# A paged attention loop in a decoder layer: the next head's scores and exponentials moved ahead of this head's values and of the sample's transposes

## The chip, the cores and the metric

The kernel runs on 1 core of one Trainium2 chip. A core has TensorE (PE in the profile; PEld is its weight load), VectorE (DVE), ScalarE (ACT), GpSimd (POOL) and SyncE (SP), each with an instruction stream of its own that runs in order; they wait for one another through semaphores. POOL and SP issue the transfers of this stretch. The metric is device time in microseconds (us) from start to end of one execution; 0.2% of it, about 4.8 us, is the smallest change that is told from none here.

## What is computed

One decoder layer for a prompt of 512 tokens and a sample group of 8 sequences with 4 new tokens each. The change touches the attention of the mixer, which has two halves:

```
# prompt, 8 heads, 512 x 512, causal
s = (einsum('bqhr,bkr->bhqk', qa, kv_c) + einsum('bqhd,bkd->bhqk', qp, k_pe)) * MLA_SCALE
p = softmax(where(causal, s, -inf)); o = p @ values
# sample, 8 sequences, 2048 cached positions in 16 pages of 128, plus 4 new ones
s_past = q_abs @ past_c + q_pe @ past_pe;  s_new = q_abs @ kv_c + q_pe @ k_pe
p = softmax(where(visible, concat(s_past, s_new) * MLA_SCALE, -inf))
o = p[:past] @ past_c + p[past:] @ kv_c
```

Most large products are made in three passes of the form high x high, high x low, low x high, where each fp32 operand is split into a rounded part (made by a copy to fp32r, here called high) and the remainder (a subtraction, called low).

## The kernel before

The layer is one long program per engine, each written out by hand, so the order of the work on an engine is the order of its text. About 450 us in, after the projections, comes the attention loop. It makes 8 turns (`attend_turn`, a loop of three times two and two more written out). Turn h finishes **prompt head h** and **sample sequence h**, and prepares number h + 1 of each.

On TensorE a turn is (lines of the profile in brackets):

1. ten transposes of the head's normalised probabilities `PR` into PSUM banks 0 to 3 [L2274], and the spread of the sample's maxima, `gather_max` [L2265];
2. the head's values, from the split probabilities `PTH` and split values `VH`, into bank 6 [L2285];
3. the scores of head h + 1, `head_scores`, into banks 0 to 3 [L2237 for the main part, L2240 for the rotary part];
4. the transposes of the sample's probabilities `S` into bank 5, and their sum [L2295 to L2297];
5. the sample's values, from the loaded tile `page_rows` (`NAT`) into bank 7 [L2303, L2305]; their end is the semaphore `pvs`;
6. `page_scores(h + 1)`: the next sequence's scores from the loaded tile `page_cols` (`KT`) into bank 4 [L2253, L2256]; their end is the semaphore `kt_used`;
7. two small products that lay out the sample's result [L2312].

ScalarE copies the transposes out as the high part [L824], takes the sample's exponentials (`sample_exp`, L803 to L805), copies the next values' high part [L828], copies the sample's transposes out [L831, L832], and only then takes the exponentials of head h + 1 (`head_exp`, L795) and makes the high parts of head h + 2 (`stage_hi`, four copies, L812 to L815). VectorE makes the low parts (L1485 for the probabilities, `stage_lo` for queries and keys, L1467 to L1471, L1499 for the values), writes the head's output [L1496] and adds its squares [L1504, L1505], adds the causal mask to the scores and takes their maxima (`head_bias`, L1419 to L1424), normalises (L1456 to L1459), and does the sample's small steps.

The page tiles have one buffer each. SP waits for `kt_used` and then issues 16 transfers of 192 KB for `page_cols` [L463]; POOL waits for `pvs` and issues 16 of 128 KB for `page_rows` [L589]. TensorE waits for all 16 before steps 5 and 6.

Ahead of the loop VectorE splits head 0 (`stage_q`, `stage_k`, L1386 to L1398) and then copies the sample's queries out of PSUM (`q_abs_sample`, L1441). ScalarE waits for that copy before it converts two weight units [L632], POOL makes their low parts [L572], and SP waits for those to issue the second half of the first `page_cols` load.

Of the kernel before, what the change touches and what calls it, by code (L numbers as in the profile page):

```python
# [25 lines left out]
P = 128  # L26
# [116 lines left out]
def trunk(nc, w_stream, x_t, mem_t, gains, consts, w_sp_t, w_sp_4, b_sp, w_uk_t, w_uv_p, pool_t, pool_n,  # L143
          pages, mem_k_t, mem_v_p, y_t, kv_t, pe_t, mk_t, mv_p, cv_t, x_keep, h_keep, h_sums):
    with ExitStack() as ctx:
# [88 lines left out]
        PEH = place("k_rope_split", [P, NP], F32R, TB + 58880)  # L234
# [10 lines left out]
        QRH = place("q_rope_head_split", [P, 2, NP], F32R, TB + 16384)  # L245
# [101 lines left out]
        stack, group = C[:, C_STACK:C_STACK + 128], C[:, C_GROUP:C_GROUP + 4]  # L347
        def first_bank(g):

            return 6 if g == 2 else 2 * (g % 2)  # L350

        P_AT = (0, 128, 384, 768)

# [261 lines left out]
        def _(act):  # L615
# [174 lines left out]
            def head_exp(h):  # L790

                act.wait_ge(nb, h + 1)
                for qb in range(4):
                    n = (qb + 1) * 128
                    last = nc.scalar.activation(PR[:, P_AT[qb]:P_AT[qb] + n], PSUM[:, qb, 0:n], ACT.Exp,  # L795
# [12 lines left out]
            def stage_hi(h, pair, hp):  # L808

                r, o = slice(ROPE * hp, ROPE * hp + ROPE), slice(ROPE - ROPE * hp, P - ROPE * hp)  # L810
                sr = Q[r, bass.ds(pair + 8, 1), 0:NP]
                nc.scalar.activation(QH[:, 0:1, :], Q[:, bass.ds(h, 1), 0:NP], ACT.Copy)  # L812
                nc.scalar.activation(KH[:, 0:1, :], KK[:, bass.ds(h, 1), :], ACT.Copy)
                nc.scalar.activation(QRH[o, 0:1, :], sr, ACT.Copy)
                nc.scalar.activation(QRH[r, 0:1, :], sr, ACT.Copy).then_inc(qk_hi, 1)  # L815

            def attend_turn(i, hp, left):

                h = i * 2 + hp
                for kb in range(4):  # L820
                    w = NP - 128 * kb
                    act.wait_ge(pt, h * 4 + (kb + 1))
                    lo = 0 if kb < 3 else 128
                    nc.scalar.copy(PTH[kb][:, 0, lo:lo + w], PSUM[:, kb, 128 * kb:NP]).then_inc(pt_hi, 1)  # L824
# [5 lines left out]
                act.wait_ge(s_t, h + 1)  # L830
                nc.scalar.copy(PST[:, :, :], PSUM[:, 5, :].rearrange("p (g q) -> p g q", g=QUART))  # L831
                nc.scalar.copy(PNT[0:NS, :], PSUM[0:NS, 7, 256:256 + NS]).then_inc(pst, 1)  # L832
                if left > 0:
                    head_exp(h + 1)
                if left > 1:
                    stage_hi(h + 2, i + 1, hp)
# [311 lines left out]
        def _(dve):  # L1148
# [142 lines left out]
            proj_lo(7, PEH[ROPE:P, :], Z[ROPE:P, Z_PE, 0:NP], PEH[ROPE:P, :])  # L1291
# [27 lines left out]
            nc.vector.tensor_copy(MVO[:, :, :], PSUM[:, 2:4, :]).then_inc(t_out, 1)  # L1319

# [61 lines left out]
            def stage_q(h, pair, hp, link):  # L1382
# [29 lines left out]
            causal = C[:, C_CAUSAL:C_CAUSAL + 128]  # L1412
# [13 lines left out]
            def sample_part_max(b):  # L1426
# [4 lines left out]
                step(tt(SNW[:, :], PSUM[0:NS, 5, 0:NS], C[0:NS, bass.ds(b * NS + C_NEW, NS)], ALU.add))  # L1431
# [30 lines left out]
            def stage_lo(h, pair, hp):  # L1462
# [5 lines left out]
                for half in (o, r):  # L1468
                    last = tt(QRH[half, 1:2, :], sr, QRH[r, 0:1, :].bitcast(F32), ALU.subtract)
                last.then_inc(stg_q, 1)  # L1470
                tt(KH[:, 1:2, :], KK[:, bass.ds(h, 1), :], KH[:, 0:1, :].bitcast(F32), ALU.subtract).then_inc(stg_k, 1)  # L1471

            normalise(0)
            sample_part_max(0)
# [1225 lines left out]
```

## Time and profile before

| | us |
|---|---|
| median of 3 runs | 2411.22 |
| lowest, highest | 2409.64, 2413.49 |
| the profiled execution | 2412.32 |
| its span, from first to last instruction | 2410.7 |
| attention loop, from the first `page_scores` to the last `page_rows` product | 470.5 to 626.3 |
| busy over the whole span: PE, PEld, DVE, ACT, POOL | 93%, 90%, 75%, 41%, 17% |

Busy shares are over the whole kernel, most of which is the squared-ReLU MLP. The attention loop is 6% of the span, and it has to be read from the timeline of that stretch. A row of the timeline gives the start, the length, the engine, the line and the operation; in brackets behind it stands how long the engine had been idle before it, and which instruction or transfer ended that. The granted clock is a share of TensorE's full speed.

### The profile page before, as it was taken

How to read it: one execution, taken by the hardware profiler on the slowest of the kernel's cores; microseconds unless marked ns; L12 is line 12 of the kernel's file. 1: busy time of each engine (PE TensorE's matmuls, PEld its weight loads, DVE VectorE, ACT ScalarE, POOL GpSimd, SP SyncE). 2: the span in 40 equal slices, each digit the busy share in tenths (PEclk: the TensorE clock that was granted, in tenths of full speed). 3: DMA queues.
4: the chain of work that ended last, by engine and by line, in shares of the span. 5: the costliest groups of instructions: out<-in, count | busy, mean ns of one | idle time of the engine just before them, and what ended most of it. 6: DMA issues, size and time to landing. Idle time of an engine off the chain costs nothing.

```text
span 2410.7 us, 46184 instructions
## 1 busy us (share of the span) xinstructions
PE 2248.6 (93%) x17495; PEld 2180.0 (90%) x17495; DVE 1801.5 (75%) x2855; ACT 994.8 (41%) x1482; POOL 417.4 (17%) x298
## 2 busy tenths in 40 slices
PE   7999998677799997999999999999899999999996
PEld 7999987555699997999999999999899999999995
DVE  5332267676543445999999999999998888989987
ACT  5222242244311233544444444444544544445543
POOL 2434353344144431310000000000000000000000
PEclk9999999899899999999999999999999999999998
DMA  6222243477432223434444444445756566666653
GB/s 241 88 86 88 95 138 106 133 260 266 173 107 87 87 97 141 153 126 160 151 160 151 155 141 149 160 151 200 215 161 164 175 172 179 174 177 176 164 128 120
DMA packets 108233, 364.84 MB, mean 151 GB/s; under 512 B 14449, under 2 KB 30866, under 8 KB 106706
## 3 DMA queue, kind: packets, MB, share of 16 engines
q1 hardware_dynamic: 92880, 307.60, 37.8%
q0 software_dynamic: 11472, 37.40, 7.6%
q10 hardware_dynamic: 3762, 18.21, 2.0%
q8 instruction: 80, 1.31, 0.2%
q14 instruction: 39, 0.32, 0.0%
HBM read 299.44 MB, written 63.71 MB: 151 GB/s over the span
## 4 chain that ended last, share of the span: by engine, by line
PE 56%; issue 25%; POOL 10%; DVE 6%; DMA 2%; SPq 1%; ACT 1%; POOLq 0%; DVEq 0%; ACTq 0%
PE psum L2471 26%; PE psum L2518 26%; POOL hl L572 9%; DMA page_rows<-in_pool_n 1%; DMA page_cols<-in_pool_t 1%; PE psum L2026 1%; PE psum L2303 1%; SPq L463 1%; PE psum L2200 1%; PE psum L2253 0%; DVE x_out L2013 0%; DVE square L1213 0%; PE psum L2559 0%; DVE up_units L1752 0%; DVE rstd_x L1181 0%
## 5 line engine op out<-in xcount | busy, mean ns | idle before, releaser
L2026 PE MATMUL psum<-xg,hl 128*128 128x272 f32 x4128 | 529.8, 291 | 31.6 <-DVE xg L1176 20.3
L2026 PEld LDWEIGHTS psum<-xg,hl 128*128 128x128 f32 x4128 | 526.0, 191 | 34.4 <-POOL hl L572 21.2
L1006 ACT CAST hl_blocks<-up_units 128x768 fp32r<-128x768 f32 x248 | 207.3, 836 | 588.5 <-PE psum L2518 315.8
L572 POOL TENSOR_TENSOR hl<-raw,hl 128x1024 fp32r<-128x1024 f32 x128 | 315.6, 2467 | 562.3 <-ACT hl L632 467.9
L2471 PE MATMUL psum<-x_terms,hl_blocks 128*128 128x272 f32 x1890 | 266.9, 288 | 0.5 <-DVE hl_blocks L1761 0.5
L1761 DVE TENSOR_TENSOR hl_blocks<-up_units,hl_blocks 128x768 fp32r<-128x768 f32 x248 | 236.7, 955 | 26.5 <-ACT hl_blocks L1006 26.4
L2471 PEld LDWEIGHTS psum<-x_terms,hl_blocks 128*128 128x128 f32 x1890 | 248.8, 188 | 0.7 <-DVE hl_blocks L1761 0.7
L632 ACT CAST hl<-raw 128x1024 fp32r<-128x1024 f32 x100 | 104.5, 1047 | 351.1 <-PE psum L2026 270.9
L605 POOL DMA_DIRECT2D x_keep<-down_out x31 | 26.5, 853 | 1209.9 <-DVE down_out L1944 1209.9
L2518 PE MATMUL psum<-hidden_terms,hl_blocks 128*128 128x272 f32 x1536 | 217.0, 289 | 9.1 <-DVE hidden_terms L1827 3.4
L2518 PEld LDWEIGHTS psum<-hidden_terms,hl_blocks 128*128 128x128 f32 x1536 | 201.8, 189 | 11.6 <-DVE down_out L1931 3.6
L2471 PE MATMUL psum<-x_terms,hl 128*128 128x272 f32 x1440 | 190.0, 287 | 0.0
L2471 PEld LDWEIGHTS psum<-x_terms,hl 128*128 128x128 f32 x1440 | 184.1, 188 | 0.0
L1752 DVE TENSOR_TENSOR up_units<-up_units 128x512 f32<-128x512 f32 x248 | 171.6, 692 | 8.5
L1768 DVE TENSOR_TENSOR hl_sums<-up_units,hl_sums 128x1024 fp32r<-128x1024 f32 x124 | 151.7, 1224 | 13.6 <-ACT hl_sums L1012 13.6
L2471 PE MATMUL psum<-x_terms,hl_sums 128*128 128x272 f32 x1080 | 160.0, 288 | 1.8 <-DVE hidden_out L1739 1.8
L2518 PE MATMUL psum<-hidden_sums,hl_sums 128*128 128x272 f32 x1152 | 157.9, 290 | 1.2 <-DVE half_sum L1790 1.2
L2518 PE MATMUL psum<-hidden_sums,hl 128*128 128x272 f32 x1152 | 156.7, 289 | 0.4 <-DVE half_sum L1790 0.4
L1768 DVE TENSOR_TENSOR hl<-up_units,hl 128x1024 fp32r<-128x1024 f32 x124 | 151.5, 1221 | 2.2 <-ACT hl L1012 2.2
L2518 PEld LDWEIGHTS psum<-hidden_sums,hl_sums 128*128 128x128 f32 x1152 | 150.3, 189 | 2.1 <-DVE half_sum L1790 2.1
L2518 PEld LDWEIGHTS psum<-hidden_sums,hl 128*128 128x128 f32 x1152 | 149.6, 189 | 0.6 <-DVE half_sum L1790 0.6
L1012 ACT CAST hl_sums<-up_units 128x1024 fp32r<-128x1024 f32 x124 | 129.9, 1048 | 42.0 <-DVE up_units L1756 39.8
(339 smaller groups left out, 3458.5 us busy)
## 6 DMA issues: line engine op xcount, KB each, us to landing
up_units<-in_w_stream SPq DMA_DIRECT2D x248, 512.0 KB, 3.7
raw<-in_w_stream SPq DMA_DIRECT2D x128, 512.0 KB, 3.5
page_cols<-in_pool_t SPq DMA_DIRECT2D x128, 192.0 KB, 5.8
h_keep<-hidden_out SPq DMA_DIRECT2D x32, 544.0 KB, 2.7
h_sums<-hidden_sums_out SPq DMA_DIRECT2D x32, 544.0 KB, 3.0
hidden_sums_raw<-h_sums SPq DMA_DIRECT2D x32, 544.0 KB, 5.3
x_keep<-down_out POOLq DMA_DIRECT2D x31, 544.0 KB, 6.0
page_rows<-in_pool_n POOLq DMA_DIRECT2D x128, 128.0 KB, 4.1
```

Of the source, the lines that this page charges most:

```text
L463: sp.dma_start(KT[q][:, g, :], pool_t[bass.ds(pages_of[QUART * q + g], 1), :, :] .rearrange("a p n -> (a p) n")).then_inc(ld_kt[q], 16)
L572: nc.gpsimd.tensor_tensor(HL[s % 2][:, 1, :, :], RAW[:, s, :, :], HL[s % 2][:, 0, :, :].bitcast(F32), ALU.subtract).then_inc(w_lo, 1)
L605: pool.dma_start(x_keep[:, 2 * o:2 * o + 2, :], CST[r % 2][:, :, :], accum_op=ALU.add)\
L632: nc.scalar.copy(HL[n % 2][:, 0, :, :], RAW[:, n % 4, :, :]).then_inc(w_hi, 1)
L1006: nc.scalar.copy(HLA[r % 2][:, 0, :, :], UW[:, r % 4, 2:8, :]).then_inc(u_hi, 1)
L1012: nc.scalar.copy(HLU[s][:, 0, :, :], UW[:, 4 + s, :, :]).then_inc(w_hi, 1)
L1752: tt(d[:, 2:6, :].rearrange("p (a m) n -> p a (m n)", a=2), both[:, :, 0:256], w[:, 2:4, :].rearrange("p (a m) n -> p a (m n)", a=1).to_br ...
L1761: tt(HLA[r % 2][:, 1, :, :], UW[:, r % 4, 2:8, :], HLA[r % 2][:, 0, :, :].bitcast(F32), ALU.subtract)\
L1768: tt(HLU[s][:, 1, :, :], UW[:, 4 + s, :, :], HLU[s][:, 0, :, :].bitcast(F32), ALU.subtract)\
L2026: last = mm(PSUM[:, s + half, 0:HALF], HL[slot][:, wp, blk, :], src[:, xp, k, HALF * half:HALF * (half + 1)], start=start and n == 0, stop ...
L2471: last = mm(PSUM[:, TERM_BANK[term], 0:HALF], w, x_term(i, term, xp), start=u == 0 and q == 0 and n3 == 0, stop=u == 3 and q == 1 and n3 == 2)
L2518: last = mm(PSUM[:, TERM_BANK[term], 0:HALF], w, h_term(p % 8, term, xp), start=p == pairs[0] and n3 == 0, stop=p == pairs[-1] and n3 == 2)
```

## The change

The scores of a head move from PSUM banks 0 to 3 into banks 0 to 2 (`SCORE_AT`), the transposes of the probabilities into banks 3, 5 and 6 (`TRANS_AT`), and the sample's transposes into bank 4. So scores of head h + 1 and transposes of head h lie side by side. The rotary part of the scores gets a different form: the query's high part in one half of the partitions and its low part in the other, against two tiles of the key (`PEH`, now only its high part, and the new `PEL`), which takes one copy and one subtraction less per head. The causal mask is added by TensorE (a product of the identity with the mask, for each of the four blocks) in place of VectorE's L1419. ScalarE now writes the head's output and squares it; VectorE adds the square at the end of the turn.

```diff
+        Q_ORDER = (0, 2, 3, 1)
+        SCORE_AT = ((1, 0), (2, 0), (1, 128), (0, 0))
+        TRANS_AT = ((3, 0), (5, 0), (6, 0), (6, 256))
...
             def stage_hi(h, pair, hp):
...
-                nc.scalar.activation(QRH[o, 0:1, :], sr, ACT.Copy)
-                nc.scalar.activation(QRH[r, 0:1, :], sr, ACT.Copy).then_inc(qk_hi, 1)
+                nc.scalar.activation(one(QRH[r, :]), Q[r, bass.ds(pair + 8, 1), 0:NP], ACT.Copy).then_inc(qk_hi, 1)
...
                 sample_exp(h)
+                if left > 1:
+                    act.wait_ge(sc, h * 4 + 24)
+                    stage_hi(h + 2, i + 1, hp)
                 if left > 0:
-                    act.wait_ge(pv, h + 1)
+                    head_exp(h + 1)
+                act.wait_ge(s_t, h + 1)
+                nc.scalar.copy(PST[:, :, :], PSUM[:, 4, :].rearrange("p (g q) -> p g q", g=QUART))
+                nc.scalar.copy(PNT[0:NS, :], PSUM[0:NS, 7, 256:256 + NS]).then_inc(pst, 1)
+                act.wait_ge(pv, h + 1)
+                nc.scalar.activation(Q[:, bass.ds(h, 1), 0:NP], PSUM[:, 6:7, :], ACT.Copy)
+                nc.scalar.activation(TMP[1][:, 0:NP], PSUM[:, 6, :], ACT.Square).then_inc(h_out, 1)
...
             def stage_q(h, pair, hp, link):
...
-                ts(QRH[o, 0:1, :], sr, 1.0, None, ALU.mult)
-                link(ts(QRH[r, 0:1, :], sr, 1.0, None, ALU.mult))
+                link(ts(one(QRH[r, :]), sr, 1.0, None, ALU.mult))
                 tt(QH[:, 1:2, :], sq_, QH[:, 0:1, :].bitcast(F32), ALU.subtract)
-                for half in (o, r):
-                    last = tt(QRH[half, 1:2, :], sr, QRH[r, 0:1, :].bitcast(F32), ALU.subtract)
-                last.then_inc(stg_q, 1)
+                tt(one(QRH[o, :]), sr, one(QRH[r, :]).bitcast(F32), ALU.subtract).then_inc(stg_q, 1)
...
             def head_bias(h):
 
-                dve.wait_ge(sc, h + 17)
-                for qb in range(4):
-                    d = PSUM[:, qb, 128 * qb:128 * qb + 128]
-                    last = tt(d, d, causal, ALU.add)
-                step(last)
-                for qb in range(4):
-                    last = nc.vector.reduce_max(HM[:, qb:qb + 1], PSUM[:, qb, 0:128 * (qb + 1)], AX)
+                for n, qb in enumerate(Q_ORDER):
+                    dve.wait_ge(sc, h * 4 + (17 + max(n, 1)))
+                    last = nc.vector.reduce_max(HM[:, qb:qb + 1], scores(qb, 0, 128 * (qb + 1)), AX)
...
-                for qb in range(4):
+                for n, qb in enumerate(Q_ORDER):
...
+                    for part in (PEH, PEL):
+                        mm(scores(qb, 0, w), QRH[:, 128 * qb:128 * qb + 128], part[:, 0:w], start=False, stop=False)
+                    mm(scores(qb, 128 * qb, 128 * qb + 128), ident, causal, start=False, stop=True).then_inc(sc, 1)
+                    if n == 0 and between is not None:
+                        gather_max(between)
...
+                pe.wait_ge(ex, b + 1)
                 for r in range(RT):
...
+                    if kb == 2:
+                        pe.wait_ge(h_out, h + 1)
...
-                gather_max(h)
-
-                pe.wait_ge(h_out, h + 1)
+
+                if final:
+                    gather_max(h)
+                else:
+                    head_scores(h + 2, h)
+
                 pe.wait_ge(stg_v, h + 1)
+                pe.wait_ge(pt_lo, h * 4 + 5)
                 for kb in range(4):
-                    pe.wait_ge(pt_lo, h * 4 + (kb + 2))
...
-                if not final:
-                    head_scores(1 - hp, h + 2)
-
```

VectorE's turn is reordered to match: probabilities' low parts, the sample's bias, `stage_sample(h + 1)`, `head_bias(h + 1)`, `stage_lo(h + 2)`, `normalise(h + 1)`, the sample's rows, the values' low part, the sample's maxima of h + 1, its result, and last the sum of squares.

TensorE in a turn, from the transposes [L2274] to the end of the next head's scores, before:

```order
L2274 MATMUL psum<-consts_sb,probs 128x128 x10
L2265 MATMUL psum<-sample_quarter_spread,consts_sb 128x4
L2282 ISA
L2285 MATMUL psum<-probs_t_118,v_head_split 128x512 x3
L2282 REGISTER_ALU
L2285 MATMUL psum<-probs_t_119,v_head_split 128x384 x3
L2282 REGISTER_ALU
L2285 MATMUL psum<-probs_t_120,v_head_split 128x256 x3
L2282 REGISTER_ALU
L2285 MATMUL psum<-probs_t_121,v_head_split 128x256 x3
L2232 REGISTER_ALU
L2237 MATMUL psum<-k_head_split,q_head_split 128x256 x3
```

and the last block of scores and what follows it, after:

```order
L2240 MATMUL psum<-k_head_split,q_head_split 128x256 x3
L2243 MATMUL psum<-k_rope_hi,q_rope_head_split 128x256
L2243 MATMUL psum<-k_rope_lo,q_rope_head_split 128x256
L2244 MATMUL psum<-consts_sb 128x128
L2292 ISA
L2296 MATMUL psum<-probs_t_119,v_head_split 128x512 x3
L2296 MATMUL psum<-probs_t_120,v_head_split 128x384 x3
L2296 MATMUL psum<-probs_t_121,v_head_split 128x256 x3
L2296 MATMUL psum<-probs_t_122,v_head_split 128x256 x3
L2303 MATMUL psum<-consts_sb,sample_probs 128x128 x4
```

The values (L2285, now L2296) stood ahead of the next head's scores and now stand behind them; each block of scores ends with the mask product L2244.

ScalarE in a turn, from the sample's exponentials on, before:

```order
L803 ACTIVATE sample_probs,sample_sum<-psum,sample_bias 128x512
L805 ACTIVATE new_probs,sample_sum<-new_scores,sample_bias 32x32
L828 ISA
L828 ACTIVATE v_head_split<-v_heads 128x512
L831 COPY sample_probs_t<-psum 128x512
L832 COPY new_probs_t<-psum 32x32
L792 REGISTER_ALU
L795 ACTIVATE probs,head_sum<-psum,head_bias 128x128
L795 ACTIVATE probs,head_sum<-psum,head_bias 128x256
L795 ACTIVATE probs,head_sum<-psum,head_bias 128x384
L795 ACTIVATE probs,head_sum<-psum,head_bias 128x512
L812 ISA
```

and after, from the staging copies on:

```order
L832 ACTIVATE k_head_split<-k_heads 128x512
L833 ISA
L833 ACTIVATE q_rope_head_split<-q_heads 64x512
L815 ACTIVATE probs,head_sum<-psum,head_bias 128x128
L815 ACTIVATE probs,head_sum<-psum,head_bias 128x256
L815 ACTIVATE probs,head_sum<-psum,head_bias 128x384
L815 ACTIVATE probs,head_sum<-psum,head_bias 128x512
L850 COPY sample_probs_t<-psum 128x512
L851 COPY new_probs_t<-psum 32x32
L853 ISA
L853 ACTIVATE q_heads<-psum 128x512
L854 ACTIVATE square_57<-psum 128x512
```

The copies of the sample's transposes (L831 and L832, now L850 and L851) stood ahead of the four exponentials and now stand behind them and behind the three staging copies.

## Rows read from the trace of the kernel before

**Rows 1.** Timeline of PE: the last page scores of each turn, 8 in all.
```profile
473.60 1.05 PE L2256 MATMUL psum<-page_cols,q_rope_batch 128*32 128x512 f32 x8
489.67 1.42 PE L2256 MATMUL psum<-page_cols,q_rope_batch 128*32 128x512 f32 x8
511.51 1.25 PE L2256 MATMUL psum<-page_cols,q_rope_batch 128*32 128x512 f32 x8
531.05 1.07 PE L2256 MATMUL psum<-page_cols,q_rope_batch 128*32 128x512 f32 x8
549.37 1.07 PE L2256 MATMUL psum<-page_cols,q_rope_batch 128*32 128x512 f32 x8
568.44 1.07 PE L2256 MATMUL psum<-page_cols,q_rope_batch 128*32 128x512 f32 x8
590.00 1.30 PE L2256 MATMUL psum<-page_cols,q_rope_batch 128*32 128x512 f32 x8
609.25 1.07 PE L2256 MATMUL psum<-page_cols,q_rope_batch 128*32 128x512 f32 x8
```
**Rows 2.** Timeline of PE: where page tiles are first used, other turns.
```profile
504.98 3.64 PE L2303 MATMUL psum<-page_rows,sample_probs_t 128*32 128x256 f32 x32 [2.93 <-DMA page_rows<-in_pool_n]
...
529.34 1.92 PE L2253 MATMUL psum<-page_cols,q_abs_batch 128*32 128x512 f32 x16 [0.54 <-DMA page_cols<-in_pool_t]
...
564.11 1.93 PE L2303 MATMUL psum<-page_rows,sample_probs_t 128*32 128x256 f32 x32 [0.82 <-ACT new_probs_t L832]
565.85 0.59 PE L2305 MATMUL psum<-latent_sample_rows,new_probs_t 128*32 128x256 f32 x2
...
583.54 3.64 PE L2303 MATMUL psum<-page_rows,sample_probs_t 128*32 128x256 f32 x32 [3.12 <-DMA page_rows<-in_pool_n]
...
603.67 1.93 PE L2303 MATMUL psum<-page_rows,sample_probs_t 128*32 128x256 f32 x32 [1.34 <-DMA page_rows<-in_pool_n]
```
**Rows 3.** Timeline of PE: turn 3, from its transposes to the next pages.
```profile
532.66 1.29 PE L2274 MATMUL psum<-consts_sb,probs 128*128 128x128 f32 x10
533.78 0.28 PE L2265 MATMUL psum<-sample_quarter_spread,consts_sb 128*128 128x4 f32 x2
534.69 2.21 PE L2285 MATMUL psum<-probs_t,v_head_split 128*128 128x512 f32 x12 [0.62 <-DVE probs_t L1485]
538.69 0.59 PE L2237 MATMUL psum<-k_head_split,q_head_split 128*128 128x256 f32 x3 [1.79 <-DVE k_head_split L1471]
...
541.99 0.60 PE L2295 MATMUL psum<-consts_sb,sample_probs 128*128 128x128 f32 x4
...
544.06 1.94 PE L2303 MATMUL psum<-page_rows,sample_probs_t 128*32 128x256 f32 x32 [1.02 <-DMA page_rows<-in_pool_n]
545.81 0.59 PE L2305 MATMUL psum<-latent_sample_rows,new_probs_t 128*32 128x256 f32 x2
547.66 1.92 PE L2253 MATMUL psum<-page_cols,q_abs_batch 128*32 128x512 f32 x16 [1.26 <-DMA page_cols<-in_pool_t]
```
**Rows 4.** Timeline of ACT: first exponential and first staging copy of turn 3.
```profile
545.04 0.37 ACT L795 ACTIVATE probs<-psum,head_bias 128x128 f32<-128x128 f32 x1 [1.32 <-DVE head_bias L1424]
...
547.07 0.64 ACT L812 ACTIVATE q_head_split<-q_heads 128x512 fp32r x1
```
**Rows 5.** Windows: us, busy and count of PE, PEld, DVE, ACT, POOL; clock, DMA, GB/s.
```profile
540.00:550.00 10.00, 7.72 (x76) 4.55 (x76) 6.14 (x19) 5.09 (x14) 2.77 (x5) 1.00 0.82 279
580.00:590.00 10.00, 6.88 (x53) 3.41 (x56) 4.17 (x16) 5.09 (x14) 1.17 (x2) 0.66 0.50 175
```
**Rows 6.** Timeline of DVE, ACT and PE: from head 0's split to the first pages.
```profile
449.22 0.42 DVE L1388 TENSOR_SCALAR q_rope_head_split<-q_heads 64x512 fp32r<-64x512 f32 x1
450.38 1.38 DVE L1391 TENSOR_TENSOR q_rope_head_split<-q_heads,q_rope_head_split 64x512 fp32r<-64x512 f32 x2
453.98 1.99 ACT L632 CAST hl<-raw 128x1024 fp32r<-128x1024 f32 x2 [19.45 <-DVE q_abs_sample L1441]
...
470.55 3.24 PE L2253 MATMUL psum<-page_cols,q_abs_batch 128*32 128x512 f32 x16 [10.79 <-DMA page_cols<-in_pool_t]
```

More of the change, by code:

```diff
@@ L233, in trunk @@
         KVH = place("latent_split", [P, 2, RT, TOK], F32R, TB + 50176)
-        PEH = place("k_rope_split", [P, NP], F32R, TB + 58880)
+        PEH = place("k_rope_hi", [P, NP], F32R, TB + 58880)
+        PEL = place("k_rope_lo", [P, NP], F32R, TB + 18432)
         VT = place("v_rows", [P, 4, 1024], F32, TB + 55 * T)
@@ L347, in trunk, with one @@
         stack, group = C[:, C_STACK:C_STACK + 128], C[:, C_GROUP:C_GROUP + 4]
+        def one(t):
+            return t.rearrange("p (a n) -> p a n", a=1)
         def first_bank(g):
@@ L352, in trunk, with scores, probs_block @@
         P_AT = (0, 128, 384, 768)
+        Q_ORDER = (0, 2, 3, 1)
+        SCORE_AT = ((1, 0), (2, 0), (1, 128), (0, 0))
+        TRANS_AT = ((3, 0), (5, 0), (6, 0), (6, 256))
+        def scores(qb, first, last):
+            bank, at = SCORE_AT[qb]
+            return PSUM[:, bank, at + first:at + last]
+        def probs_block(kb, first, last):
+            bank, at = TRANS_AT[kb]
+            return PSUM[:, bank, at + first - 128 * kb:at + last - 128 * kb]
+        causal = C[:, C_CAUSAL:C_CAUSAL + 128]
         ld_c, ld_g, ld_m, ld_sp, ld_uk, ld_uv, ld_x2, ld_mk, ld_cv, ld_pg = [
@@ L794, in head_exp @@
                     n = (qb + 1) * 128
[L795 removed]
+                    last = nc.scalar.activation(PR[:, P_AT[qb]:P_AT[qb] + n], scores(qb, 0, n), ACT.Exp,
                                                 bias=HN[:, qb:qb + 1], scale=MLA_SCALE,
@@ L1467, in stage_lo @@
                 tt(QH[:, 1:2, :], Q[:, bass.ds(h, 1), 0:NP], QH[:, 0:1, :].bitcast(F32), ALU.subtract)
-                for half in (o, r):
-                    last = tt(QRH[half, 1:2, :], sr, QRH[r, 0:1, :].bitcast(F32), ALU.subtract)
-                last.then_inc(stg_q, 1)
+                tt(one(QRH[o, :]), sr, one(QRH[r, :]).bitcast(F32), ALU.subtract).then_inc(stg_q, 1)
                 tt(KH[:, 1:2, :], KK[:, bass.ds(h, 1), :], KH[:, 0:1, :].bitcast(F32), ALU.subtract).then_inc(stg_k, 1)
@@ L1505, in attend_turn @@
-                step(tt(ACCA[:, 0:NP], ACCA[:, 0:NP], TMP[1][:, 0:NP], ALU.add))
-                if not last:
+                if left > 0:
+                    stage_sample(h + 1)
                     head_bias(h + 1)
+                if left > 1:
+                    stage_lo(h + 2, i + 1, hp)
+                if left > 0:
+                    normalise(h + 1)
                 dve.wait_ge(pvs, h + 2)
@@ L1512, in attend_turn @@
                 ts(SO[:, :], PSUM[:, 7, 0:256], SR[:, :], None, ALU.mult).then_inc(s_rows, 1)
-                if not last:
-                    normalise(h + 1)
+                if left > 0:
+                    dve.wait_ge(v_hi, h + 1)
+                    tt(VH[:, 1, :, :], VV[:, :, bass.ds((h + 1) * 128, 128)], VH[:, 0, :, :].bitcast(F32), ALU.subtract)\
+                        .then_inc(stg_v, 1)
                     sample_part_max(h + 1)
@@ L2227, in _, with head_scores @@
             pe.wait_ge(t_out, G_KV + 16)
-            def head_scores(hp, h1):
+            def head_scores(h1, between=None):
                 pe.wait_ge(stg_q, h1)
                 pe.wait_ge(stg_k, h1)
-                for qb in range(4):
+                for n, qb in enumerate(Q_ORDER):
                     w = max(256, 128 * (qb + 1))
                     for n3, (qp, kp) in enumerate(PASSES):
-                        mm(PSUM[:, qb, 0:w], QH[:, qp, 128 * qb:128 * qb + 128], KH[:, kp, 0:w], start=n3 == 0,
+                        mm(scores(qb, 0, w), QH[:, qp, 128 * qb:128 * qb + 128], KH[:, kp, 0:w], start=n3 == 0,
                            stop=False)
-                    for part in range(2):
-                        last = mm(PSUM[:, qb, 0:w], QRH[:, part, 128 * qb:128 * qb + 128], PEH[:, 0:w], start=False,
-                                  stop=part == 1)
-                last.then_inc(sc, 1)
+                    for part in (PEH, PEL):
[3 more added lines that the diff above has]
+                        gather_max(between)
             def page_scores(b):
```

69 lines of the change are left out of this document (26 added, 43 removed).

## Prediction

> **What bounds the kernel now.** Only the attention loop and the split just ahead of it change, so I read the timeline of TensorE there first, then the granted clock by windows, then the other engines. The last page scores of each turn [rows 1] mark the turns. Their ends are 474.65, 491.09, 512.76, 532.12, 550.44, 569.51, 591.30 and 610.32 us (start plus length), so the turns that begin with them last 16.4, 21.7, 19.4, 18.3, 19.1, 21.8 and 19.0 us. Turns 1 to 6 sum to 119.2 us; turn 7 has no next head.
>
> What ends last in a turn? In rows 2 and 3 look at the brackets: TensorE stands waiting for `page_rows` or `page_cols`, in each of turns 1 to 6 for at least one of them. The compute engines are named only at 564.11 (and in two other turns), by 0.82 us, which is ScalarE's copy of the sample's transposes. The page tiles have one buffer each, so a load begins only where its tile was last read. From the end of the page scores to the next `page_cols`: 547.66 - 532.12 = 15.5 us, and 529.34 - 512.76 = 16.6 us; these are the ends of four such turns. After the gate the page scores take 550.44 - 547.66 = 2.8 us. So the shortest turn that this load allows is 15.5 + 2.8 = 18.3 to 16.6 + 2.8 = 19.4 us, which is what the four undisturbed turns show. The turn is paced by transfers, not by the order of matmuls.
>
> The two long turns are something else: their `page_rows` products start 13.9 us (504.98 - 491.09) and 14.0 us (583.54 - 569.51) after the turn's begin, behind an idle stretch of 2.93 and 3.12 us, and take 3.64 us in place of 1.93 [rows 2]. In windows, 580 to 590 us has a granted clock of 0.66, a mix of the 2.4 and the 1.2 GHz level, where 540 to 550 has 1.00 [rows 5]. From that start to the turn's end it is 7.8 us, against 2.3 + 2.8 = 5.1 at the high level. Their loads came late because the turn before ended only 3.1 us after its own `page_rows` products (569.51 - 566.44, rows 1 and 2), so that both loads ran side by side nearly from the start. Where that distance was 4.0 us (turn 3: 550.44 - 546.40) or where the turn before was itself slow (turn 6), the rows were there by 12.4 us (603.67 - 591.30); in turn 3 by 11.9.
>
> **The change, part by part.** I call the time from a turn's begin to the point where TensorE could start the `page_rows` products the engines' chain.
>
> *The engines' chain before.* In turn 3, sample's transposes start 541.99 - 532.12 = 9.9 us into the turn, end at 543.04 (544.06 less 1.02), and the copy adds 0.82: 11.7 us [rows 2, 3]. In it TensorE waits 0.62 us for the probabilities' low part and 1.79 for the keys' low part.
>
> *After.* The transposes begin at 0.5 and end at 1.7. The next scores have banks of their own and were split a turn earlier, so both waits go: scores last 541.99 - 538.69 = 3.3 us, plus `gather_max` 0.3 (0.28, rows 3), plus four mask products. A mask product is not in the trace; the nearest row is that same 0.28 us for two instructions of 4 columns; from below it is 0.1 where loads of weights overlap, from above 0.4. I take 0.3, as the row of the same engine and weights size, so 1.2 in all (0.4 to 1.6). Scores end at 1.7 + 3.3 + 0.3 + 1.2 = 6.5 us. The low parts of the probabilities are needed only then; before they were ready 534.69 - 532.12 = 2.6 us in, and VectorE now has one addition of 0.7 ahead of them, so the slack of over 3 us hides it. Values 2.2 (8.7), sample's transposes 1.05 (9.8).
>
> ScalarE is the longer branch. It waits for all scores (6.5), makes three staging copies at 0.64 (8.4), the four exponentials in 547.07 - 545.04 = 2.0 us (10.5) [rows 4], and only then the sample's copies, 0.82 (11.3). Behind ScalarE's new wait stand the exponentials, the copies and the head's output; TensorE waits for the copies. So the chain is 11.3 us against 11.7 in a clean turn: of 2.4 us of waits taken from TensorE, 1.2 goes to mask products and most of the rest to exponentials that now stand ahead of the copy. If mask products cost the bounds, it is 10.5 to 11.7. VectorE loses the mask additions, a subtraction, the squares and the head's copy, and has nothing late: it waits in the turn now.
>
> *What of it reaches the turn.* The rows land 11.9 to 12.4 us in, after 11.3. Then 2.3 us, to about 14.6; `page_cols` lands at 15.5 to 16.6; 2.8 more. A clean turn stays 18.3 to 19.4, middle 18.8. The earlier engines only wait longer.
>
> *The idle stretch.* Before, idle time was spread over four places; now it lies in one, from 9.8 us to the landing at 12.2, 2.4 us, between 1.8 (no fall of the clock behind it in turn 3) and 2.93 (a fall). I expect a fall in about half of these turns. Such a turn is 12.2 + 7.8 = 20.0 us. The Trainium skill, page TensorE: Matmul & The Clock Gate, section "HAM oscillation — how this bites in real kernels", says that a loop whose matmuls are followed by a wait for a transfer can drop to the low clock in every single iteration. This is the rule that speaks against the change; what it would do here is the second rival. The trace agrees in turns 1 and 5 and not in the others.
>
> *Turn by turn.* Turn 0 has its pages loaded; only the chain counts: 16.4 - 0.4, so -0.4 at most; I take -0.3. Turn 1 follows a turn with a short distance (both tiles ready), so its rows land late again: 21.7, as before. Turns 2 to 6: three clean at 18.8, two at 20.0, sum 96.4, against 97.6. The gain there is that turn 4, where the scores ran at the low clock and rows started 13.7 us in (564.11 - 550.44), starts them at 12.2, so turn 5 is not late any more. Sum of turns 1 to 6: 118.1 against 119.2, -1.1 us. Turn 7 waits for its rows, a fixed time after the rows before: 0.
>
> *Ahead of the loop.* Head 0's split loses one copy, 0.42 us, and one subtraction, half of 1.38, 0.69 [rows 6]: 1.1 us. Behind them on VectorE stands the copy of the sample's queries, ScalarE waits for it (453.98), then POOL, then SP's second half of the first pages, and TensorE has waited 10.79 us for them at 470.55. This chain has no slack, so the first turn begins 1.1 us sooner. The new low part `PEL` replaces one of half the partitions and the same length; it moves behind the memory values' copy, where VectorE then waits for a transfer: 0.
>
> Sum: -1.1 - 0.3 - 1.1 = -2.5 us. The profiled execution was 2412.3 and would be 2409.8; it was 1.1 over the median, so the median goes from 2411.2 to **2408.7 us**, within 0.2% (4.8 us), which is about what a measurement can tell here.
>
> **The rivals.**
>
> *Earlier rows (faster).* If TensorE takes the rows at 12 us in every turn, the next load of rows has a head start on the columns, the distance stays at 4 us and no turn is long. Turns 1 to 6 at 18.8 make 112.8, -6.4; with -1.4 from entry and turn 0, -7.8: 2403.4 us. For it speaks that turns 3 and 6 show early rows behind a wide distance; against it that turn 0 leaves a short distance and that the idle stretch is now in one piece. Chance 0.25.
>
> *The clock (slower).* The idle stretch ahead of the rows makes the clock fall in every turn, and a slow turn with both tiles ready ends in a short distance, so the next rows land at 13.9 again. Six turns of 21.7 make 130.2, +11.0; less 1.4, +9.6: 2420.8 us. It decides at a mean turn of 119.2 + 1.4 + 4.8 = 125.4 over 6, 20.9 us; below that the time is not slower. For it: both turns with an idle stretch near 3 us fell. Against it: a fall with rows at 12.2 costs only 1.2 us over a clean turn, since the column load covers the rest. Chance 0.13.
>
> *The copies come late.* The exponentials stand ahead of the sample's copies; if the scores end a microsecond later than I have them, the chain is 12.3 us, and the rows wait on ScalarE. That is at the landing time itself, up to 0.4 us per turn, +2.4 over six, so about -0.1: 2411.1 us. Chance 0.09.
>
> *That it does not do what it says*, the scores still waiting for their split, is not likely: the split of head h + 2 is done within turn h, 4 us before it ends. Its time would be that of before, and it is within the last case.
>
> **How the numbers follow.** Forecast 0.53 (2408.7; its own range 2405 to 2413, from clean turns at 18.3 or 19.4), faster rival 0.25, clock 0.13, late copies 0.09. The range 2403 to 2416 takes in the faster rival and leaves out the far half of the clock. Faster by over 0.2% (below 2406.4): 0.25 and a little of the forecast, 0.27. Slower (above 2416.0): 0.14. Same: 0.59.
>
> **What would show it.** Page scores end 18 to 20 us apart, with TensorE's waits named DMA ahead of L2303 and L2253 positions; the next head's scores start right behind the transposes with no idle; the waits for `k_head_split` and `probs_t` are gone; one idle stretch over 2 us ahead of the rows; first pages near 469.4. If turns fall under 18 us, transfers were not the pace and I am wrong at the root. If ScalarE is named ahead of the rows in most turns, the third rival holds; if the granted clock of the loop falls to 0.7 and turns exceed 20.9, the second.

## The result, and the profile after

| | before | after |
|---|---|---|
| median, us (14 runs each) | 2411.24 | 2415.93 |
| lowest to highest | 2407.09 to 2415.5 | 2411.65 to 2418.83 |
| profiled span | 2410.7 | 2414.1 |

The ratio is 1.0016, with a 95% interval of 1.0009 to 1.0023: the change makes the kernel slower by about 4 us. That is within the 0.2% called "same" and inside the range given, but it is a loss where a gain of 2.5 us was forecast, and the interval excludes a gain. Ratios here and below are the recorded ones; the quotients of the printed medians differ from them by up to 0.16%, so a difference of a few us depends on which of the two is used.

First the turns, as in [rows 1]: timeline of TensorE in the changed kernel, the last page scores of each turn. All rows below are of one profiled execution per kernel.

```profile
471.07 1.90 PE L2260 MATMUL psum<-page_cols,q_rope_batch 128*32 128x512 f32 x8
488.27 1.42 PE L2260 MATMUL psum<-page_cols,q_rope_batch 128*32 128x512 f32 x8
508.37 1.05 PE L2260 MATMUL psum<-page_cols,q_rope_batch 128*32 128x512 f32 x8
528.61 1.28 PE L2260 MATMUL psum<-page_cols,q_rope_batch 128*32 128x512 f32 x8
549.16 1.36 PE L2260 MATMUL psum<-page_cols,q_rope_batch 128*32 128x512 f32 x8
569.64 1.19 PE L2260 MATMUL psum<-page_cols,q_rope_batch 128*32 128x512 f32 x8
589.89 1.44 PE L2260 MATMUL psum<-page_cols,q_rope_batch 128*32 128x512 f32 x8
610.87 1.11 PE L2260 MATMUL psum<-page_cols,q_rope_batch 128*32 128x512 f32 x8
```

They end at 472.97, 489.69, 509.42, 529.89, 550.52, 570.83, 591.33 and 611.98 us. Turns 1 to 6 last 19.7, 20.5, 20.6, 20.3, 20.5 and 20.7, in sum 122.3 us against 119.2. Before there were four turns near 19 and two near 21.7; now they are all alike, near 20.5.

Why they are alike is seen in turn 3. Timeline of TensorE in the changed kernel, the counterpart of [rows 3]:

```profile
530.47 1.29 PE L2282 MATMUL psum<-consts_sb,probs 128*128 128x128 f32 x10
531.52 0.60 PE L2240 MATMUL psum<-k_head_split,q_head_split 128*128 128x256 f32 x3
...
535.86 2.17 PE L2296 MATMUL psum<-probs_t,v_head_split 128*128 128x512 f32 x12
537.87 0.60 PE L2303 MATMUL psum<-consts_sb,sample_probs 128*128 128x128 f32 x4
538.40 0.20 PE L2304 MATMUL psum<-consts_sb,new_probs 32*32 32x32 f32 x1
538.53 0.38 PE L2305 MATMUL psum<-sample_sum,consts_sb 128*128 128x2 f32 x2
543.43 3.64 PE L2311 MATMUL psum<-page_rows,sample_probs_t 128*32 128x256 f32 x32 [4.51 <-DMA page_rows<-in_pool_n]
```

The reorder did what it says. No row carries a wait from the transposes to the sample's transposes; the next head's scores follow at once, and the 0.62 and 1.79 us of [rows 3] are gone. Then TensorE stands idle for 4.51 us in one piece, and the `page_rows` products take 3.64 us where they took 1.94. The other turns' gates in the same view:

```profile
502.69 2.90 PE L2311 MATMUL psum<-page_rows,sample_probs_t 128*32 128x256 f32 x32 [3.96 <-DMA page_rows<-in_pool_n]
...
522.63 3.64 PE L2311 MATMUL psum<-page_rows,sample_probs_t 128*32 128x256 f32 x32 [4.21 <-DMA page_rows<-in_pool_n]
...
563.57 3.64 PE L2311 MATMUL psum<-page_rows,sample_probs_t 128*32 128x256 f32 x32 [4.01 <-DMA page_rows<-in_pool_n]
```

Turns 5, 6 and 7 follow in the same way, with 4.23, 4.58 and 3.97 us idle and products of 3.64 us. In the kernel before it was three of these seven turns: 1 and 5, which the prediction counts, and also turn 7, in this row of its timeline:

```profile
621.88 3.64 PE L2303 MATMUL psum<-page_rows,sample_probs_t 128*32 128x256 f32 x32 [5.53 <-DMA page_rows<-in_pool_n]
```

Windows of the loop say the same. The columns are those of [rows 5]; the last three numbers are the granted clock, the busy share of the DMA engines and the GB/s. First the kernel before, then the changed one:

```profile
475.00:625.00 150.00, 111.46 (x896) 79.66 (x895) 101.35 (x294) 58.31 (x167) 60.90 (x112) 0.92 0.75 249
```

```profile
475.00:625.00 150.00, 116.87 (x909) 84.06 (x911) 76.95 (x234) 59.47 (x175) 60.09 (x112) 0.85 0.76 248
```

The granted clock is 0.92 and 0.85. The bytes per second, 249 and 248 GB/s, say little, because both windows hold the same seven loads to their end; from 475 to 600 us, while turns still follow one another, they are 260 and 255.

**Where the 2.9 us in the loop come from.** It began 1.7 us sooner (474.65, now 472.97), turn 0 took 0.3 more, turns 1 to 6 took 3.1 more, and turn 7 ended at 629.18 against 626.33 us, so 17.2 against 16.0, 1.2 more: its rows landed 12.75 us into it, against 11.56 before. The sum is +2.9; the span grew by 3.4, and the last 0.5 us lie behind the loop.

### The profile page after: what moved, and what is told of

It reads as the page before. It is cut to its first block, busy times and chain, and to the rows that moved or that the text cites. A ratio compares the mean times of both kernels' runs of the same rounds, so it can differ in the third digit from the quotient of the medians.

```text
span 2414.1 us, 46239 instructions
## 1 busy us (share of the span) xinstructions
PE 2260.7 (94%) x17559; PEld 2189.4 (91%) x17559; DVE 1779.3 (74%) x2798; ACT 996.5 (41%) x1491; POOL 418.6 (17%) x298
## 4 chain that ended last, share of the span: by engine, by line
PE 56%; issue 26%; POOL 10%; DVE 5%; DMA 2%; ACT 1%; POOLq 0%; SPq 0%; ACTq 0%; DVEq 0%
PE psum L2479 26%; PE psum L2526 25%; POOL hl L592 9%; DMA page_rows<-in_pool_n 2%; PE psum L2311 1%; PE psum L2029 1%; PE psum L2203 1%; DVE x_out L2016 0%; DVE square L1234 0%; PE psum L2567 0%; DVE up_units L1755 0%; DVE rstd_x L1202 0%; DVE hl_sums L1771 0%; POOL page_rows L609 0%; PE psum L2499 0%
## 5 line engine op out<-in xcount | busy, mean ns | idle before, releaser
L1771 DVE TENSOR_TENSOR hl_sums<-up_units,hl_sums 128x1024 fp32r<-128x1024 f32 x124 | 151.7, 1223 | 13.6 <-ACT hl_sums L1033 13.6
L2479 PEld LDWEIGHTS psum<-x_terms,hl_sums 128*128 128x128 f32 x1080 | 145.0, 188 | 2.0 <-issue 2.0
```

The source lines that it names most:

```text
L1771: tt(HLU[s][:, 1, :, :], UW[:, 4 + s, :, :], HLU[s][:, 0, :, :].bitcast(F32), ALU.subtract)\
L2479: last = mm(PSUM[:, TERM_BANK[term], 0:HALF], w, x_term(i, term, xp), start=u == 0 and q == 0 and n3 == 0, stop=u == 3 and q == 1 and n3 == 2)
```

## The experiments

The theory: one idle stretch per turn, ahead of the pages, puts TensorE at its low clock for the page products, and so the turn is longer. Its rivals: the loads alone pace the turn and the clock costs nothing; or ScalarE's copies, now behind the exponentials, are late.

### Filling the idle stretch

`after_fill16` and `after_fill4` are the changed kernel with this, 16 or 4 times per turn:

```diff
+                for _ in range(16):
+                    mm(PSUM[:, 3, :], PEH[:, 0:128], PEL[:, :], start=True, stop=True)
                 pe.wait_ge(pst, h + 2)
                 pe.wait_ge(ld_nat, (h + 1) * (16 * PAGES))
```

> The changed kernel with 16 more products per turn (128x128 by 128x512, fp32r, into bank 3, which nothing reads), behind the sample's transposes and ahead of the wait for page_rows. They add work and no result. At the granted clock of 1.00 they would take about 3.5 us of the 4.2 us that TensorE stands idle there in the changed kernel. Clock theory (the one long idle stretch drops the clock, and the low clock makes the page products long): the clock in the loop goes from 0.84 to about 1.00, the page_rows products from 3.64 to 1.93 us, turns from 20.4 to 18.5-19 us, so turns 1 to 6 gain 9 to 11 us: about 2405 us. Loads theory (the landing of the pages alone paces the turn, the clock costs nothing): the clock rises, turns stay at 20.4, 2416 us. If TensorE's own work paced the turn, 3.5 us more per turn would cost: 2440 us.

Measured: 2407.56 us, against 2412.17 for the kernel before on the same chip, ratio 0.9984 (0.9975 to 0.9993). The changed kernel itself stood at 1.0016 against the kernel before in its own runs. So 3.9 us of useless work per turn took some 8 us off. Timeline and window of this kernel:

```profile
537.60 3.90 PE L2308 MATMUL psum<-k_rope_lo,k_rope_hi 128*128 128x512 f32 x16
541.43 1.93 PE L2313 MATMUL psum<-page_rows,sample_probs_t 128*32 128x256 f32 x32
...
544.81 1.92 PE L2257 MATMUL psum<-page_cols,q_abs_batch 128*32 128x512 f32 x16 [1.04 <-DMA page_cols<-in_pool_t]
```

```profile
475.00:625.00 150.00, 139.13 (x1092) 105.85 (x1091) 78.17 (x239) 63.79 (x181) 60.09 (x112) 0.98 0.75 247
```

The clock is 0.98, the `page_rows` products are back at 1.93 us, and the gate of the turn is `page_cols` again. Turns 2 to 6 last 18.3 to 19.4 us, what the prediction had for clean ones; turn 1 still lasts 20.6. The six together take 114.4 us against 122.3. This shows the theory, because the edit adds work and takes none away, so that only the clock can have given the time back. It does not show the shortest turn: in turns 2 to 6 the rows' products start right behind the added ones, 12.7 us in and without a wait, so 16 products fill the whole stretch, and fewer might serve.

> The same with 4 products per turn, 0.9 us of work, which leaves an idle stretch of over 3 us. Clock theory: too little, the clock still falls ahead of the rows in most turns; the time is that of the changed kernel, 2416 us, at most 2 us less. If merely having more work on TensorE, and not the idle stretch, were what helps, it would give a quarter of what the 16 give: 2 to 3 us.

Measured: 2406.31 us (2400.09 to 2415.22), ratio 0.9978 (0.9965 to 0.999). I had expected 2 us off the changed kernel at most, and by the ratios it is 9, so this missed. The 12 runs fall in two groups, six from 2400.1 to 2404.6 and six from 2408.0 to 2415.2. The profiled execution has a span of 2410.5 us, is of the upper group, and looks as I expected: idle 2.24 to 3.50 us ahead of the rows in turns 1 to 6, and rows of 3.20 to 3.64 us. For the lower group there is no trace, but each run has its granted clock over the whole kernel: 0.975 to 0.979 in the lower group, 0.970 to 0.975 in the upper, and 0.976 to 0.980 in the runs of `after_fill16`. So it kept more of the clock, with a quarter of the added work; in which turns is not shown.

`before_fill` puts 8 such products between values and scores and 6 ahead of the rows in the kernel before. The 6 write the bank of the head's values, so they first wait until those have been read (`h_out`).

> The kernel before with 8 such products between the head's values and the next scores (bank 3), where it stands idle 1.8 us, and 6 ahead of the page_rows wait (bank 6). They add work and no result. Clock theory: the two long turns (21.7 us) lose the low clock, from 7.8 to 5.1 us each for the page products, so -5 us, and the other turns stay at 18.3 to 19.4: about 2406 us. If the clock costs nothing because the loads pace all turns: 2411 us. If the added products get in the way of a turn that was not waiting: 2413 us.

Measured: 2408.06 us, ratio 0.9986 (0.9977 to 0.9995), clock 0.98 in the loop. So the kernel before lost about 3 to 4 us to the clock as well. In turn 1, which had a gate at the low clock [rows 2], the timeline now reads:

```profile
504.70 1.93 PE L2308 MATMUL psum<-page_rows,sample_probs_t 128*32 128x256 f32 x32 [1.09 <-DMA page_rows<-in_pool_n]
...
509.42 1.92 PE L2253 MATMUL psum<-page_cols,q_abs_batch 128*32 128x512 f32 x16 [2.37 <-DMA page_cols<-in_pool_t]
```

The products of that gate take 1.93 us for 3.64, but the turn falls only from 21.7 to 21.1 us, since the columns are not there for another 2.37; turn 5, the other long one, falls from 21.8 to 18.9. With the clock held up in both, the two orders give 0.9984 and 0.9986 of the kernel before, and turns 1 to 6 take 114.4 and 115.1 us: the new order is worth next to nothing while the loads pace the turn. The two carry 16 and 14 added products, so they are compared only roughly. By these ratios the low clock cost the changed kernel 7.7 us and the kernel before 3.4; the difference, 4.3, is about the 3.9 us by which the change is slower.

### The copies' place

`after_copies_first`: the changed kernel with the two copies of the sample's transposes moved ahead of `head_exp(h + 1)`:

```diff
+                act.wait_ge(s_t, h + 1)
+                nc.scalar.copy(PST[:, :, :], PSUM[:, 4, :].rearrange("p (g q) -> p g q", g=QUART))
+                nc.scalar.copy(PNT[0:NS, :], PSUM[0:NS, 7, 256:256 + NS]).then_inc(pst, 1)
                 if left > 0:
                     head_exp(h + 1)
-                act.wait_ge(s_t, h + 1)
-                nc.scalar.copy(PST[:, :, :], PSUM[:, 4, :].rearrange("p (g q) -> p g q", g=QUART))
-                nc.scalar.copy(PNT[0:NS, :], PSUM[0:NS, 7, 256:256 + NS]).then_inc(pst, 1)
```

> The changed kernel with ScalarE's copies of the sample's transposes put back ahead of the next exponentials (behind the staging copies' wait for the scores is kept). Loads and clock theories: the page_rows are not there for another 2 us, so the place of the copies is worth nothing in turns 1 to 6; 2416 us within 1.5 us. If the late copies (third rival) were what made it slower, 2411 us.

Measured: 2413.45 us (2400.52 to 2417.74), ratio 1.0003 (0.999 to 1.0016). It lies between what the two said, and its interval overlaps that of the changed kernel, so the time alone settles nothing. The trace does, for the one turn whose pages are loaded beforehand: turn 0 lasts 14.6 us, 16.7 with the copies behind. There they are the gate:

```profile
481.02 1.93 PE L2311 MATMUL psum<-page_rows,sample_probs_t 128*32 128x256 f32 x32 [0.82 <-ACT new_probs_t L849]
```

In the changed kernel the same row reads 3.50 us with 1.69 idle ahead, so the late copy costs twice, as a wait and as a clock. In turns 1 to 6 the gate is the DMA in both (3.38 to 4.50 us idle here). These six turns take 120.0 us together against 122.3; whether the copies' place has a part in that, one execution of each does not show.

### The loads made small

`before_narrow` and `after_narrow` move the first 64 columns of each page only, from the second sequence on, so the other columns are stale and the sample's result is not the layer's:

```diff
-                        sp.dma_start(KT[q][:, g, :], pool_t[bass.ds(pages_of[QUART * q + g], 1), :, :]
+                        c = 384 if b == 0 else 64
+                        sp.dma_start(KT[q][:, g, 0:c], pool_t[bass.ds(pages_of[QUART * q + g], 1), :, 0:c]
...
-                    pool.dma_start(NAT[:, g, :], pool_n[bass.ds(rows_of[g], 1), :, :]
+                        pool.dma_start(NAT[:, g, 0:c], pool_n[bass.ds(rows_of[g], 1), :, 0:c]
```

> The kernel before, where from the second sequence on each page transfer brings only its first 64 columns (of 384 and of 256): the number of transfers and all waits stay, the bytes fall to a fifth, and the sample's output is that of stale columns. If loads pace the turns, they fall to what the engines' chain needs: 11.7 + 2.3 + 2.8 = 16.8 us, so turns 1 to 6 gain 18 us: about 2393 us. If bytes do not matter and issue does (16 issues at 0.58 us on POOL, 9.3 us, plus landing), turns fall less, to some 17.5.

> The same cut of the bytes in the changed kernel. Here the reorder itself is measured, without the wait for pages. By the prediction's own sum the chain is 11.3 us, by the changed trace (transposes end at 8.9 us into the turn, ScalarE's copies at 10.8) 11.0: turns of 11.0 + 5.1 = 16.1 us, 0.5 to 0.7 us less each than the kernel before with the same cut, 4 us in all: about 2388 us. If the reorder hurts by itself (mask products, late copies), it comes out slower than the kernel before with the same cut.

Measured: 2396.22 us, ratio 0.9941 (0.9925 to 0.9957), and 2390.07 us, ratio 0.9927 (0.991 to 0.9944). The loads did pace the turns: turns 1 to 6 of the old order are 16.7 to 17.1 us, as the engines' chain of 16.8 foretold, with ScalarE as the gate. It is their bytes that do it: their number stayed, POOL still takes 9.3 us per turn to issue its 16 transfers, against 9.4, and yet the turns are below the 17.5 expected if issue were the bound.

```profile
504.82 1.93 PE L2305 MATMUL psum<-page_rows,sample_probs_t 128*32 128x256 f32 x32 [0.82 <-ACT new_probs_t L834]
```

The new order is 6 us ahead by medians and 3.4 by the ratios, in 4 runs each with intervals that overlap. The 7.7 us by which its profiled loop ends earlier (602.85 against 610.54) do not come from turns 1 to 6, which last 100.3 us against 100.9. The loop begins 3.9 us sooner, and turn 0 is 2.9 us shorter (15.1 against 18.0). So the gain of 0.5 to 0.7 us per turn that I expected is not there. Windows, the old order and then the new:

```profile
475.00:600.00 125.00, 101.21 (x874) 74.89 (x868) 101.12 (x293) 57.66 (x165) 57.14 (x105) 0.99 0.27 61
```

```profile
475.00:600.00 125.00, 106.86 (x909) 77.95 (x911) 75.21 (x226) 58.96 (x173) 59.88 (x112) 0.93 0.29 63
```

and a gate of the new order in the timeline of TensorE:

```profile
497.30 3.60 PE L2313 MATMUL psum<-page_rows,sample_probs_t 128*32 128x256 f32 x32 [1.95 <-ACT new_probs_t L853]
```

Even without the loads the new order loses clock, 0.93 against 0.99, behind waits of 1.69 to 1.95 us for ScalarE. Turn 2, where the products behind such a wait took 1.93 us, lasts 15.6; turns 1, 3, 4 and 5, where they took 2.76 to 3.60, last 17.3 to 17.6, and turn 6, with a wait of 0.74 us, 14.7. The old order's turn 2 lasts 17.1 and its turns 1, 3, 4 and 5 16.7 to 17.0. So the new order gains 1.4 us in turn 2 and 2.0 in turn 6, and the clock takes most of that back in the other four.

### Releasing the tiles in parts

If loads pace the turn, the remedy is to let them begin sooner and to work off most of a tile before its last page lands. `after_pair_half` and `before_pair_half`:

```diff
+                for two_q in ((0, 1), (2, 3)):
+                    for q in two_q:
+                        pe.wait_ge(ld_kt[q], (b + 1) * (16 * QUART))
+                    for r in range(RT):
+                        for q in two_q:
+                            mm(PSUM[NS * q:NS * q + NS, 4, :], QA[:, r, :], KT[q][:, :, 128 * r:128 * r + 128],
...
+                    if two_q[0] == 0:
+                        last.then_inc(kt_half, 1)
...
+                for kb in range(QUART):
+                    for g in range(kb, PAGES, QUART):
...
+                                       .rearrange("a p n -> (a p) n")).then_inc(ld_nat if kb < 2 else ld_nb, 16)
...
+                pe.wait_ge(ld_nat, (h + 1) * (8 * PAGES))
                 for kb in range(QUART):
+                    if kb == 2:
+                        pe.wait_ge(ld_nb, (h + 1) * (8 * PAGES))
```

SP waits for `kt_half` before it reloads quarters 0 and 1, and for `kt_used` before quarters 2 and 3.

> The changed kernel with page tiles used and released in parts: the page scores run for quarters 0 and 1, release these to SP, then for quarters 2 and 3; page_rows land in the order of use, and the first half is used before the second has landed. Loads theory: the column load begins about 1.4 us sooner and the last half is worked off in half the time, so turns fall by 1.5 to 3 us against 20.4; with a shorter idle stretch the clock falls less often: 2398 to 2406 us. If the clock alone matters and the loads do not pace, nothing is gained beyond the 2406 us of the filled kernels; if the split of the page scores costs its overlap (four column groups at once before, two now, 1.4 us more), 2414 us.

> The same release in parts in the kernel before. Loads theory: turns fall from 19.9 to 17.5-18.5 us, where the engines' chain of 16.8 us is nearly the bound: 2399 to 2405 us. Here the waits of the old order would begin to count, so the changed kernel with the same release should be up to 4 us faster than this one; if the clock decides instead, this one, whose idle time is spread, is the faster of the two.

Measured: 2399.85 us, ratio 0.9958 (0.9946 to 0.997), and 2406.07 us, ratio 0.9985 (0.9976 to 0.9994). Now the new order is the faster of the two, with intervals apart: 0.27%, 6 us. I had expected up to 4, and 2398 to 2406 us for the one and 2399 to 2405 for the other. Its turns 1 to 6 last 18.3 to 19.3 us. The profiled executions, 4 us apart, put little of that into turns 1 to 6 (111.8 against 112.4 us) and more into turn 0 (15.9 against 17.3) and turn 7 (11.8 against 14.5). What gates the first of its rows in turns 1 to 6 is no longer a transfer but ScalarE:

```profile
499.62 3.50 PE L2323 MATMUL psum<-page_rows,sample_probs_t 128*32 128x256 f32 x32 [1.95 <-ACT new_probs_t L859]
```

So I put the copies first as well. `release_copies` is `after_pair_half` with the edit of `after_copies_first`; `release_copies_fill4` adds the 4 products.

> The changed kernel with release in parts and, besides, ScalarE's copies of the sample's transposes ahead of the next exponentials. With release in parts the trace named these copies as what gates the page_rows products, with 1.95 us of idle behind the sample's transposes, against 0.82 where they stand first, and the clock fell behind some of these stretches. So the third rival is real there: turns should lose 1.1 us each and the falls of the clock, 16.7 to about 15.6: 2388 to 2395 us, the fastest of all. If the loads (14 to 15 us of transfer per turn) are the next bound, or the exponentials behind the copies are late for the next turn, it stays at 2400 us.

> The same with the 4 added products per turn ahead of the page_rows wait, 0.9 us of work into a stretch of 0.8 us that waits for ScalarE. If the clock has stopped falling in the loop, they bring nothing or cost up to 0.1 us per turn: the time of the kernel without them within 2 us. If it still falls, 3 to 6 us less.

Measured: 2391.59 us (2388.47 to 2397.35), ratio 0.993 (0.9916 to 0.9944), the fastest kernel of the study and, by the ratio, 17 us under the one before; and 2395.10 us, ratio 0.9933 (0.992 to 0.9946), which is no difference. The clock is up, at 0.97 in the window below, and added work brings nothing. Timeline and window of `release_copies`:

```profile
532.52 1.07 PE L2323 MATMUL psum<-page_rows,sample_probs_t 128*32 128x256 f32 x16 [0.82 <-ACT new_probs_t L857]
534.36 1.07 PE L2323 MATMUL psum<-page_rows,sample_probs_t 128*32 128x256 f32 x16 [0.76 <-DMA page_rows<-in_pool_n]
```

```profile
475.00:600.00 125.00, 112.74 (x885) 77.59 (x885) 75.55 (x230) 58.33 (x169) 58.28 (x109) 0.97 0.84 281
```

The same window of the changed kernel:

```profile
475.00:600.00 125.00, 102.38 (x805) 74.17 (x803) 70.07 (x211) 52.83 (x157) 51.50 (x96) 0.86 0.78 255
```

In this turn the idle time is 0.82 and 0.76 us in place of 4.5, and over the window the transfers run at 281 GB/s for 255. The turn from 523.26 to 540.71 us, transposes to transposes, is 17.5 us, and turns 1 to 6 last 16.3 to 19.7, on average 17.7. I had expected 15.6, so the gain came out at the middle of the range named for it but not by the turns named. Transfers are near to being the bound again: a turn moves 5.24 MB (16 times 192 and 16 times 128 KB), and 281 GB/s at a busy share of 0.84 are 335 at full share, so by estimate turns cannot average less than 15.7 us.

## Why the prediction was wrong

- **What bounds the kernel: right.** Transfers gate turns 1 to 7, and cutting their bytes took about 14 us off the old order and 21 off the new (by the ratios, 1 to 0.9941 and 1.0016 to 0.9927).
- **The terms of the sum.** Turns 1 to 6 were to give -1.1 us and gave +3.1; turn 0, -0.3 and +0.3; ahead of the loop, -1.1 and -1.7 at the loop's begin; turn 7, 0 and +1.2.
- **Ahead of the loop: right in sign, too small.** The first page scores start at 467.69 against 470.55 [rows 6], 2.9 us sooner, where 1.1 was worked out. The timeline takes this apart. Head 0's split is 1.12 us shorter (448.35 to 452.75 before, 447.95 to 451.23 after), as worked out; it also begins 0.40 us sooner; and from SP's first issue of the second half to the page scores it is 9.24 us against 10.58 (458.45 to 467.69, 459.97 to 470.55), 1.34 us less. That last part varies by itself, 9.7 and 10.8 us in `before_fill` and `before_narrow`, 9.2 to 9.9 in the other kernels of the new order with these loads whole; why it is shorter there is open. Only 1.7 of the 2.9 us reach the first turn's begin, because the page products there run at the low clock for longer (5.3 us for 4.1).
- **The engines' chain: shorter than predicted.** The scores and what is between them take 535.86 - 531.52 = 4.3 us, predicted 4.8: a mask product costs about 0.2 us, not 0.3. The sample's transposes end 9.0 us into the turn, predicted 9.8 (538.92 - 529.89). The copies of ScalarE end at 10.9, predicted 11.3.
- **The step that failed: the idle stretch.** The prediction had it from 9.8 to 12.2 us into a turn, 2.4 us long, with a fall of the clock in about half of the turns 2 to 6, and so two turns at 20.0 and three at 18.8. In turns 1 to 6 it runs from 9.0 to 13.0-13.6, 4.0 to 4.6 us long, with a fall in every one of turns 1 to 7, and turns 2 to 6 last 20.3 to 20.7. Of the 2.1 us between 2.4 and 4.5 in turn 3, 0.8 come from the chain being shorter and 1.3 from the rows landing later.
- **Why they land later.** A load of rows begins when the rows' products end. From there to its landing it takes 15.4 to 16.4 us in the changed kernel, and 15.3 to 17.1 before. How far into the next turn it lands is this length less the distance from the end of the rows' products to the end of the turn. I took the landing, 11.9 and 12.4 us, from turns 3 and 6, which followed a distance of 3.3 us, and assumed that it would stay so. At the low clock the columns have landed, or nearly, when the rows' products end, so the page scores follow at once: the distance is 550.52 - 547.90 = 2.6 us, and 2.6 to 3.0 in all these turns. The rows then land 13.0 to 13.6 us into the next turn, and the clock falls again. That it keeps itself going is seen against `after_fill16`, where the clock stays up, the page scores wait for the columns, and the distance is 3.3 to 4.1 us behind turns 1 to 5.
- **A reading that was off.** The prediction put the late rows of turn 5 before, 14.0 us, down to the short distance of 3.1 us. That is only 0.2 less than ahead of turns 3 and 6; most of it is that this load itself took 17.1 us against 15.3 and 15.7, and no run says why. The distance of 4.0 us that it names for turn 3 bears on turn 4, whose rows waited for ScalarE and show no landing.
- **The rival that held** in its mechanism is the second, the clock, which had 0.13. Its mechanism was right and its price too high: it had 21.7 us per turn and 2420.8; turns 2 to 6 last 20.3 to 20.7, some 13.2 us to the landing and 7.1 from there to the end, so that in place of +11.0 the six turns cost +3.1. By the signs named for it, a clock of 0.7 and turns over 20.9 us, it would not have been recognised: they are 0.85 and 20.4 on average. Two long turns before were already part of that price, and two of 21.7 became 20.5.
- **The late copies**, with 0.09, could not be seen behind the loads in turns 1 to 6, as argued. They cost in turn 0, and they were real as soon as loads were released in parts: of the 21 us between the changed kernel and the best (1.0016 to 0.993), the copies' place makes 7 (0.9958 to 0.993, each against the kernel before on its own chip).
- **The chances.** An idle stretch of between 1.8 and 2.93 us was treated as an even draw for each turn, each on its own. The turns are coupled through the landing, so they fall together, and the case should have had far more than 0.13. That the time still lies inside the range, by 0.1 us, is luck: the loop began 0.6 us sooner than worked out, which covered part of the turns' loss.

## What to carry to other kernels

Where a transfer into a single buffer paced this loop, a better order of the engines only gathered their waits into one, and on TensorE the gathered wait cost the clock for the products behind it. Look first at what starts the transfer: release the tile in parts, and use it in parts. The same reorder that was worth nothing or less before was worth 6 us after that, and 13 with the next gate moved too.

## What was not expected of the hardware

- Work that nobody reads made the kernel faster: 16 products, 3.9 us per turn, took 1.0016 to 0.9984, with the granted clock in the loop going from 0.85 to 0.98.
- With 4 such products the runs fell in two groups, 2400.1 to 2404.6 and 2408.0 to 2415.2 us, which neither the kernel before nor the changed one shows so widely. `after_copies_first` has one run at 2400.5, with ten of the other eleven from 2411.1 to 2417.7. The granted clocks of the runs suggest that a loop at the edge of the fall has two times.
- The same wait behind ScalarE of 1.95 us was followed by `page_rows` products at 3.50 and 3.60 us in two kernels, while 1.79 us in [rows 3] was followed by scores at full speed. The length of the wait alone does not decide it: in `release_copies` 2.24 us of waiting for rows was followed by 16 products in 1.07 us at a granted clock of 1.00, and in `after_narrow` two waits of 1.69 us were followed by products of 1.93 and of 2.99 us.
